# Two expert-mixture block loops: sixteen blocks an iteration instead of four

## The chip, the cores and the metric

The kernel runs on one core of a Trainium2 chip. The metric is device time in microseconds of one execution. Before the change three runs took 3334.97, 3336.09 and 3340.61 us; the median is 3336.09 us. The engines have their own instruction streams and meet only through semaphores: PE (TensorE, with its weight loads shown as PEld), DVE (VectorE), ACT (ScalarE), POOL (GpSimd) and SP (SyncE, which here issues most DMAs).

## The reference

Two transformer-like blocks over 1024 tokens of width 1024, all in float32. Each ends in a mixture of experts, and only these two matter here:

- First mixture: 32 experts, each token goes to 2 of them. Each expert is `silu(x @ w_gate) * (x @ w_up) @ w_down`, with 1024x256, 1024x256 and 256x1024 weights. The result is weighted and summed by token.
- Second mixture: 64 experts, each token goes to 8 of them, the same form of expert, and a shared expert computed elsewhere.

Tokens are sorted by expert at run time, so how many blocks of 128 rows are filled is known only to the running program. The router's choice gives that count.

## The kernel before, in words

The program is a sequence of phases: input projection and a gated recurrence, attention, a merge, routing, the first mixture, a gather of its results, a second mixer, routing, the second mixture, and a final layer norm. Both mixtures are the same function, `experts`.

A block is 128 rows gathered from memory by token. In the first mixture it is two halves of 64 rows, each half of one expert; in the second it is four quarters of 32 rows, each of one expert. PE computes all parts of a block at once, one under the other in the array, so each part needs its weights in its own place: part 0 reads the weights where they landed, DVE (and ACT in the second mixture) copies those of the others into staging tiles (`st_gu`, `st_dn`).

For block `i`, PE's `step(i)` does, in this order: look up the block's expert, wait for the staged weights, the gate and up matmuls (lines 1977 and 1982, 8 chunks of each part, each shown as two matmuls), transpose the hidden rows of block `i-1` (`turn_hidden`, 1995), transpose the rows of block `i+1` (`turn_rows`, 1963), and the down matmuls of block `i-1` (`finish`, 2010 and 2015). DVE copies the transposed hidden rows (2113), multiplies gate by up (2115), copies the turned rows (2117), stages the gate and up weights of block `i+1` (2099), and the down weights of block `i` (2107). ACT computes silu (2062), stages its share (2046, 2054) and moves the result out of PSUM (2070, 2076). POOL gathers rows (1893) and, in the second mixture, adds the results into memory by an indirect DMA (1914). SP loads the experts' weights, 3 MB for each expert, as PE frees their slots; its loop is not touched.

The count of filled blocks, `n`, is read into a register. The first blocks (three, on POOL four) are written out. Then a loop with a fixed number of iterations, enough for the largest possible count, holds four blocks, each behind a test `i < n` (PE), `i <= n` (DVE, ACT) or `i <= n + 1` (POOL). The tests are nested: where one fails, the engine jumps past all blocks that are left in the body, to the loop's end (line 1819, on POOL 1940), and from there back to the loop's start. So an iteration with no filled block is a failed test (1822, on POOL 1943) and the loop's own branch. The greatest count is NB = 32 in the first mixture and 112 in the second, so the loop runs 8 and 28 iterations. After it PE turns and finishes the last block (1993, 1999, 2010), and POOL waits for the last additions and then lets SP load the sums (lines 1946 to 1956, then 1878 and 1881).

Of the kernel before, what the change touches and what calls it, by code (L numbers as in the profile page):

```python
# [281 lines left out]
def lru(nc, A, G, spare, sum_d, y_d, wcol, wgate, w_low, ps):  # L282
# [9 lines left out]
    with ph.ctx:  # L292
# [25 lines left out]
        COL = LRU_COL  # L318
        GROUPS = 5
        ANGLES = ROPE // 2 + 3 + 2 * 8  # L320
# [3 lines left out]
        def _(sp):  # L324

            sp.dma_start(w_low, w_in[:, :, 2 * D:2 * D + Q_LORA + KV_LORA + ROPE]).then_inc(G.low_in, 16)
            with sp.Fori(0, NBLK - 1) as b:
                for k in range(3):
                    sp.wait_ge(group_ready, b * GROUPS + k + 1)
                    sp.dma_start(wcol[:, k], w_in[:, :, bass.ds((b + 1) * LRU_W + COL[k], LRU_W)]).then_inc(w_in_sem[k], 16)  # L330
                sp.wait_ge(group_ready, b * GROUPS + GROUPS)
                for k, src in enumerate((wa_d, wx_d)):
# [16 lines left out]
        def _(pe):  # L349
# [27 lines left out]
            with pe.Fori(0, NBLK // 2) as j:  # L377
                for u in range(2):
                    b = j * 2 + u
                    for k in range(GROUPS):  # L380
                        m = u * GROUPS + k

                        pe.wait_ge(group_taken, 1 + j * (2 * GROUPS) + max(m - 1, 0))
                        if k < 3:
# [1380 lines left out]
def experts(nc, G, E, NB, W, rows_d, out_d, loaded, stage, work, by_slot=False, more=None, then=()):  # L1765
# [6 lines left out]
    with ph.ctx:  # L1772
# [35 lines left out]
            "silu_done hid_ready h_turned h_ready y_ready share_in share_ready y_taken y_out0 y_out1 rows_summed "  # L1808
            "act_g_staged act_d_staged")
        x_in, y_out = G.xb_in, [y_out0, y_out1]  # L1810
        GROUPS = (NB + 1) // 4
        block = ph.ctx.enter_context(nc.Block())

        def steps(eng, step, own_last=False):

            n = eng.value_load(G.used, min_val=1, max_val=NB)
            for i in range(3):
                step(i, i % 2, 0)
            with eng.Fori(0, GROUPS) as j, ExitStack() as within:
                for u in range(4):  # L1820
                    i = j * 4 + (3 + u)
                    within.enter_context(eng.If(i < n) if own_last else eng.If(i <= n))
                    step(i, (3 + u) % 2, j * 32 + (16 + u // 2 * 16))
            return n

        @block.sync
# [56 lines left out]
        @block.gpsimd  # L1883
        def _(pool):
            g = nc.gpsimd

            def gather(b, slot):

                g.tensor_copy(idx[:, slot:slot + 1], G.slot_tok[:, bass.ds(b, 1)]).then_inc(idx_ready, 1)
                pool.wait_ge(idx_ready, 2 * b - 3)  # L1890

                g.tensor_tensor(mark[:, slot:slot + 1], G.tok[:, 0:1], G.tok[:, 0:1], ALU.add).then_inc(idx_ready, 1)
                g.indirect_dma_start(xb[:, slot, :], None, rows_d, bass.IndirectOffsetOnAxis(
                    ap=idx[:, slot:slot + 1], axis=0)).then_inc(x_in[slot], 16)

            def keep_share(b, slot, landed):

                pool.wait_ge(x_in[slot], landed)
                for a in range(L):
                    e = pool.value_load(G.blk_e[0:1, a, bass.ds(b, 1)], min_val=0, max_val=E - 1)  # L1900
                    last = g.tensor_copy(share[:, a, slot:slot + 1], xb[:, slot, bass.ds(e + D, 1)])  # L1901
                last.then_inc(share_in, 1)

            def scatter(b, slot, landed, others):

                pool.wait_ge(y_taken, b + 2)
                if landed is not None:
                    pool.wait_ge(y_out[slot], landed)
                g.tensor_copy(idx_y[:, slot:slot + 1], G.slot_row[:, bass.ds(b, 1)]).then_inc(idx_y_ready, 1)
                pool.wait_ge(idx_y_ready, 2 * b + 1)  # L1910
                if others is not None:
                    pool.wait_ge(y_out[1 - slot], others)
                g.tensor_tensor(mark_y[:, slot:slot + 1], G.tok[:, 0:1], G.tok[:, 0:1], ALU.add).then_inc(idx_y_ready, 1)
                g.indirect_dma_start(out_d, bass.IndirectOffsetOnAxis(ap=idx_y[:, slot:slot + 1], axis=0),  # L1914
                                     y[:, slot, :], None, compute_op=ALU.add).then_inc(y_out[slot], 16)

            n = pool.value_load(G.used, min_val=0, max_val=NB)
            if not by_slot:  # L1920
                keep_share(0, 0, 16)
            for i in range(1, 4):
                pool.wait_ge(x_turned, i)
                if not by_slot:
                    pool.wait_ge(share_in, i)
                gather(i + 1, (i + 1) % 2)
                if not by_slot:
                    if i >= 2:
                        scatter(i - 2, i % 2, None, 16 if i == 3 else None)
                    keep_share(i, i % 2, i // 2 * 16 + 16)  # L1930
            def later(i, slot, rounds):
                pool.wait_ge(x_turned, i)
                if not by_slot:
                    pool.wait_ge(share_in, i)
                gather(i + 1, 1 - slot)
                if not by_slot:
                    scatter(i - 2, slot, rounds + 16, rounds + (16 + 16 * slot))
                    keep_share(i, slot, rounds + 48)

            with pool.Fori(0, GROUPS) as j, ExitStack() as within:  # L1940
                for u in range(4):
                    i = j * 4 + (4 + u)
                    within.enter_context(pool.If(i <= n + 1))
                    later(i, u % 2, j * 32 + u // 2 * 16)

            pool.wait_ge(x_in[0], (n + 4) // 2 * 16)
            pool.wait_ge(x_in[1], (n + 3) // 2 * 16)
            pool.wait_ge(y_out[0], (n + 1) // 2 * 16)
            pool.wait_ge(y_out[1], n // 2 * 16)
            if not by_slot:  # L1950
                pool.wait_ge(x_ready, n + 2)
                pool.wait_ge(g_staged, n * (PIECES * N_DVE) + 2 * PIECES * N_DVE)
                pool.wait_ge(d_staged, n * N_DVE + N_DVE)
                pool.wait_ge(act_g_staged, n * 2 + 4)
                pool.wait_ge(act_d_staged, n + 1)
                pool.sem_inc(rows_summed, 1)

        @block.tensor
        def _(pe):
# [59 lines left out]
            start_at_one(pe, y_ready)  # L2019
            turn_rows(0, 0, 16)  # L2020
            n = steps(pe, step, True)

            pe.wait_ge(gu_ready, n)
# [11 lines left out]
        def _(a):  # L2035
# [46 lines left out]
            if ON_ACT:  # L2082
                stage_gate_up(0)
            steps(a, step)

        @block.vector
        def _(v):
# [40 lines left out]
            v.wait_ge(x_turned, 1)  # L2128
            d.tensor_copy(x_t, x_ps[:]).then_inc(x_ready, 1)  # L2129
            steps(v, step)  # L2130


# [729 lines left out]
def program(nc, A, out):  # L2862
# [10 lines left out]
    with ExitStack() as ctx:  # L2873
# [18 lines left out]
        with ExitStack() as moe:  # L2892
            moe_state(nc, moe, G, K1, E1, D, 2)
            expert_state(nc, G, W1, A["w_gate"], A["w_up"], A["w_down"])
            logits = moe.enter_context(nc.sbuf_tensor("logits_1", [P, T, GROUPS1 + E1], F32))
            with nc.sbuf_tensor("yb", [P, C, S], F32) as yb:
                G.yb = yb
                G.x2 = second[:]
                G.gate_in = [nc.alloc_semaphore(f"gate_in{i}") for i in range(2)]
                with nc.sbuf_tensor("w_gate", [P, 2, C, D // 4], F32) as w_gate:  # L2900
                    attention(nc, A, G, qk_d, v_d, mask_d, w_gate)
                    merge(nc, A, G, rows1_d, logits[:], w_gate)

            G.w_gu = moe.enter_context(nc.sbuf_tensor("w_gu_1", [P, W1, 2, C, F_EXP], F32))
            G.w_dn = moe.enter_context(nc.sbuf_tensor("w_dn_1", [P, W1, FC, D], F32))
            G.h, G.u = second, first
            route1(nc, A, G, logits[:])
            dispatch(nc, G, K1, E1, NB1, rows1_d)
            with nc.sbuf_tensor("work_1", [P, 1, D], F32) as work:
                experts(nc, G, E1, NB1, W1, rows1_d, y1_d, W1, first[:], work[:], by_slot=True)  # L2910

        with ExitStack() as moe:
# [35 lines left out]
            with nc.sbuf_tensor("more_2", [P, 5, D], F32) as more:  # L2948
                experts(nc, G, E2, NB2, W2, rows2_d, sum_d, W_EARLY, first[:], second[:], more=more[:], then=[
                        (ln[:, 0], A["ln2_g_2"]), (ln[:, 1], A["ln2_b_2"])])  # L2950
# [16 lines left out]
```

## Time and profile before

| | us |
|---|---|
| median of three runs | 3336.09 |
| span of the profiled execution, first to last instruction | 3331.2 |
| PE busy | 3055.5 (92%) |
| DVE busy | 1832.3 (55%) |
| ACT busy | 1125.1 (34%) |
| POOL busy | 550.3 (17%) |
| first mixture, first gate matmul to last down matmul | 1397.3 to about 1700 |
| second mixture, first gate matmul to last down matmul | 2391.3 to about 3274 |

The page gives no time of the profiled execution beyond its span; the median of the runs is 4.9 us above that span, which is what lies before the first and after the last instruction, with the scatter of the runs. Busy shares are means over all phases. Times in a row are microseconds from the start of the span unless the row says ns. PEq (or PEldq), DVEq, ACTq and POOLq are the engines' sequencers, which read the instructions, wait, branch and issue; an engine works through what its sequencer has queued.

### The profile page before, as it was taken

How to read it: one execution, taken by the hardware profiler on the slowest of the kernel's cores; microseconds unless marked ns; L12 is line 12 of the kernel's file. 1: busy time of each engine (PE TensorE's matmuls, PEld its weight loads, DVE VectorE, ACT ScalarE, POOL GpSimd, SP SyncE). 2: the span in 40 equal slices, each digit the busy share in tenths (PEclk: the TensorE clock that was granted, in tenths of full speed). 3: DMA queues.
4: the chain of work that ended last, by engine and by line, in shares of the span. 5: the costliest groups of instructions: out<-in, count | busy, mean ns of one | idle time of the engine just before them, and what ended most of it. 6: DMA issues, size and time to landing. Idle time of an engine off the chain costs nothing. (4 is left out here: it accounts for less than half of the span.)

```text
span 3331.2 us, 54837 instructions
## 1 busy us (share of the span) xinstructions
PE 3055.5 (92%) x17983; PEld 1496.7 (45%) x17984; DVE 1832.3 (55%) x3122; ACT 1125.1 (34%) x1385; POOL 550.3 (17%) x908
## 2 busy tenths in 40 slices
PE   8999989996999999499979998898899999999992
PEld 4444445553666444333337776344333333333330
DVE  3322244444777212444456775335388888788886
ACT  2222133333555100111113341121155555555554
POOL 1100000000000000011130000000155555455552
PEclk9999999997999999699979999998899999999996
DMA  6221021114231210699950011102397999899985
GB/s 238 93 97 44 0 89 51 51 51 98 52 77 52 76 71 32 246 387 421 421 191 26 25 38 66 67 32 86 155 333 241 353 378 371 269 333 321 316 261 183
DMA packets 177423, 557.32 MB, mean 167 GB/s; under 512 B 17436, under 2 KB 91776, under 8 KB 140160
## 3 DMA queue, kind: packets, MB, share of 16 engines
q1 hardware_dynamic: 140384, 424.31, 33.4%
q0 software_dynamic: 31968, 118.90, 13.1%
q10 hardware_dynamic: 4968, 12.74, 1.0%
q8 instruction: 64, 1.05, 0.1%
q14 instruction: 39, 0.32, 0.0%
HBM read 455.93 MB, written 99.98 MB: 167 GB/s over the span
## 5 line engine op out<-in xcount | busy, mean ns | idle before, releaser
L1977 PE MATMUL gu_ps<-w_gu,more 128*32 x1152 | 512.2, 598 | 17.2 <-DVE more L2129 7.7
L1982 PE MATMUL gu_ps<-h,more 128*32 128x512 f32 x1152 | 512.5, 598 | 0.0
L1982 PE MATMUL gu_ps<-second,more 128*32 128x512 f32 x1152 | 512.5, 598 | 0.0
L1982 PE MATMUL gu_ps<-more 128*32 128x512 f32 x1152 | 512.5, 598 | 0.0
L2010 PE MATMUL y_ps<-w_dn,hid_t 128*32 (+1 forms) x768 | 351.0, 600 | 4.4 <-DVE more L2117 2.4
L2015 PE MATMUL y_ps<-h,hid_t 128*32 128x512 f32 (+1 forms) x768 | 351.5, 601 | 0.0
L357 PE MATMUL front<-second,wcol 128*128 128x512 f32 x768 | 330.4, 592 | 4.8 <-ACTq L65 2.4
L2046 ACT ACTIVATE second<-w_gu 128x2048 f32 x148 | 275.0, 1905 | 120.8 <-issue 85.9
L2099 DVE COPY h<-w_gu 128x1024 f32 (+1 forms) x348 | 265.8, 770 | 77.9 <-issue 46.9
L1540 POOL COPY moe_idx<-moe_slot_tok 128x1 int32<-128x1 int32 x4 | 0.6, 189 | 1809.2 <-DVE moe_slot_tok L1708 1809.2
L1977 PEld LDWEIGHTS gu_ps<-w_gu,more 128*32 128x32 f32 x1152 | 121.7, 110 | 374.2 <-issue 374.1
L2015 PE MATMUL y_ps<-second,hid_t 128*32 128x512 f32 x1152 | 263.2, 598 | 0.0
L357 PEld LDWEIGHTS front<-second,wcol 128*128 128x128 f32 x768 | 145.8, 190 | 188.5 <-issue 188.5
L2099 DVE COPY more<-w_gu 128x1024 f32 x296 | 204.0, 689 | 0.0
L2062 ACT ACTIVATE act_g<-gu_ps 128x256 f32<-128x256 f32 x98 | 37.6, 384 | 449.9 <-PE gu_ps L1982 446.7
L1977 PE MATMUL gu_ps<-w_gu,work 128*64 x384 | 175.4, 611 | 10.3 <-DVE h L2099 7.6
L1914 POOL DMA_INDIRECT token_sums<-h,idx_y x72 | 177.6, 2466 | 13.6 <-issue 10.2
L1901 POOL COPY share<-moe_xb 128x1 f32 x296 | 168.5, 981 | 45.3 <-issue 45.3
L1982 PE MATMUL gu_ps<-h,work 128*64 128x512 f32 x384 | 175.4, 611 | 0.0
L2010 PEld LDWEIGHTS y_ps<-w_dn,hid_t 128*32 128x32 f32 (+1 forms) x768 | 82.4, 117 | 189.8 <-issue 186.7
L2113 DVE COPY hid_t<-h_ps 128x256 f32<-128x256 f32 x96 | 40.8, 425 | 224.2 <-PE h_ps L1995 224.2
L2054 ACT ACTIVATE second<-w_dn 128x2048 f32 x73 | 138.9, 1902 | 0.0
(483 smaller groups left out, 5942.2 us busy)
## 6 DMA issues: line engine op xcount, KB each, us to landing
w_gu<-in_w_gate_dram SPq DMA_DIRECT2D x96, 1024.0 KB, 11.8
w_gu<-in_w_up_dram SPq DMA_DIRECT2D x96, 1024.0 KB, 15.4
w_dn<-in_w_down_dram SPq DMA_DIRECT2D x96, 1024.0 KB, 15.0
wcol<-in_w_in_dram SPq DMA_DIRECT2D x12, 1024.0 KB, 5.3
qk_by_head<-stage SPq DMA_DIRECT2D x32, 384.0 KB
qk<-qk_by_head SPq DMA_DIRECT2D x16, 768.0 KB
expert_rows<-h ACTq DMA_DIRECT2D x24, 512.0 KB
w_gu<-in_w_in_dram SPq DMA_DIRECT2D x20, 512.0 KB, 4.5
```

The lines of the kernel that those rows point to most:

```text
L357: last = nc.tensor.matmul(ps[:, slot, c, h * BANK:(h + 1) * BANK], wcol[:, k, kc, c * P:(c + 1) * P], G.u[:, kc, h * BANK:(h + 1) * BANK], ...
L1901: last = g.tensor_copy(share[:, a, slot:slot + 1], xb[:, slot, bass.ds(e + D, 1)])
L1914: g.indirect_dma_start(out_d, bass.IndirectOffsetOnAxis(ap=idx_y[:, slot:slot + 1], axis=0), y[:, slot, :], None, compute_op=ALU.add).then ...
L1977: nc.tensor.matmul(gu_ps[0:SIZE, slot], x_t[:, c, 0:SIZE], w_gu[:, bass.ds(ws, 1), :, c, :].rearrange("p o g n -> p (o g) n"), start=c == ...
L1982: last = nc.tensor.matmul(gu_ps[at, slot], x_t[:, c, at], st_gu[a][:, :, c, :], start=c == 0, stop=c == C - 1)
L2010: nc.tensor.matmul(y_ps[0:SIZE, cs], hid_t[:, c, 0:SIZE], w_dn[:, bass.ds(ws, 1), c, cs].rearrange("p o n -> p (o n)"), start=c == 0, stop ...
L2015: last = nc.tensor.matmul(y_ps[at, cs], hid_t[:, c, at], st_dn[a][:, c, cs], start=c == 0, stop=c == FC - 1)
L2046: s.activation(st_gu[1][:, :, cs, :], w_gu[:, bass.ds(ws, 1), :, cs, :].rearrange("p o g c n -> p (o g) c n"), ACT.Copy).then_inc(act_g_st ...
L2054: s.activation(st_dn[1].rearrange("p c n -> p (c n)"), w_dn[:, bass.ds(e % W, 1)].rearrange("p o c n -> p (o c n)"), ACT.Copy).then_inc(ac ...
L2062: s.activation(act_g[:], gu_ps[:, slot, 0, :], ACT.Silu).then_inc(silu_done, 1)
L2099: d.tensor_copy(st_gu[a][:, :, cs, :], w_gu[:, bass.ds(ws, 1), :, cs, :].rearrange("p o g c n -> p (o g) c n")).then_inc(g_staged, 1)
L2113: d.tensor_copy(hid_t[:], h_ps).then_inc(h_ready, 1)
```

## The change

The body of each of the loops holds sixteen blocks (`U`) instead of four, each still behind its own nested test. The number of iterations becomes the least that covers the largest count: 2 for NB = 32 and 7 for NB = 112. The semaphore values that depend on the iteration are scaled (`j * 32` becomes `j * (U * 8)`, which is `j * 128`). What a block does is the same, and so is the order of blocks. PE, DVE, ACT and POOL all take the new body.

```diff
-        GROUPS = (NB + 1) // 4
+        U = 16
+        GROUPS = -(-(NB - 2) // U)
...
             with eng.Fori(0, GROUPS) as j, ExitStack() as within:
-                for u in range(4):
-                    i = j * 4 + (3 + u)
+                for u in range(U):
+                    i = j * U + (3 + u)
                     within.enter_context(eng.If(i < n) if own_last else eng.If(i <= n))
-                    step(i, (3 + u) % 2, j * 32 + (16 + u // 2 * 16))
+                    step(i, (3 + u) % 2, j * (U * 8) + (16 + u // 2 * 16))
...
             with pool.Fori(0, GROUPS) as j, ExitStack() as within:
-                for u in range(4):
-                    i = j * 4 + (4 + u)
+                for u in range(U):
+                    i = j * U + (4 + u)
                     within.enter_context(pool.If(i <= n + 1))
-                    later(i, u % 2, j * 32 + u // 2 * 16)
+                    later(i, u % 2, j * (U * 8) + u // 2 * 16)
```

## Rows read from the trace of the kernel before

**Rows 1.** Groups of the page: line, engine, operation, tiles, count, busy us, mean ns.
```profile
L1914 POOL DMA_INDIRECT token_sums<-h,idx_y x72 | 177.6, 2466 | 13.6 <-issue 10.2
...
expert_rows<-h ACTq DMA_DIRECT2D x24, 512.0 KB
```

**Rows 2.** Stretches in the second mixture: start:end, length, each engine's busy us, clock, DMA.
```profile
2475.00:2523.00 48.00, 47.91 (x432) 17.09 (x428) 39.76 (x65) 27.72 (x21) 24.85 (x40) 1.00 0.89 289
...
2885.30:2897.10 11.80, 11.71 (x106) 4.25 (x106) 8.19 (x14) 7.05 (x6) 5.88 (x10) 1.00 0.98 327
```

**Rows 3.** Waits from 2475 to 3256: us in total, times, longest.
```profile
PE gu_ps L1977 <- DVE more L2099: 3.9, 7, 2.5
...
DVE hid_t L2113 <- PE h_ps L1995: 77.0, 65, 2.6
```

**Rows 4.** DMA queues that carry instructions, 2380 to 2475: packets, MB, share.
```profile
q8 instruction: 6, 0.10, 0.4%
q14 instruction: 6, 0.05, 0.1%
```

**Rows 5.** The first of these queues, 2475 to 3265.
```profile
q8 instruction: 1, 0.02, 0.0%
```

**Rows 6.** Line 1819 on PE, 3244 to 3249: count, ns min/median/max, first and last start.
```profile
L1819 PEldq COMPARE_BRANCH  x1: 222/222/222, 3245.4 to 3245.4; - x1
```

**Rows 7.** PE in order of time: start, us, idle before in brackets.
```profile
3247.01 0.59 PE L2010 MATMUL y_ps<-w_dn,hid_t 128*32 x1
...
3247.44 0.59 PE L2010 MATMUL y_ps<-w_dn,hid_t 128*32 x1
...
3247.99 0.61 PE L1977 MATMUL gu_ps<-w_gu,more 128*32 x1
```

**Rows 8.** The same view where PE waited in mid-loop.
```profile
1508.01 0.64 PE L1977 MATMUL gu_ps<-w_gu,work 128*64 x1 [1.42 <-DVE h L2099]
...
1535.38 1.11 PE L1977 MATMUL gu_ps<-w_gu,work 128*64 x1 [3.46 <-DVE h L2099]
...
2899.89 1.05 PE L1977 MATMUL gu_ps<-w_gu,more 128*32 x1 [2.48 <-DVE more L2099]
```

**Rows 9.** Stretches just after those three waits, columns as in group 2.
```profile
2899.88:2903.50 3.62, 3.62 (x20) 0.94 (x24) 3.59 (x7) 0.78 (x1) 3.47 (x6) 0.56 1.01 423
...
1535.38:1541.30 5.92, 5.92 (x16) 1.77 (x18) 2.07 (x2) 0.00 (x0) 0.00 (x0) 0.51 1.03 430
...
1508.02:1512.00 3.98, 3.98 (x20) 1.46 (x22) 2.06 (x2) 0.00 (x0) 0.00 (x0) 1.00 1.02 420
```

**Rows 10.** DMAs by form: count, KB each, median us from issue to landing.
```profile
w_gu<-in_w_gate_dram SPq DMA_DIRECT2D x96, 1024.0 KB, 11.8
...
wgate<-in_lru_wa_dram SPq DMA_DIRECT2D x4, 256.0 KB, 2.8
```

**Rows 11.** Line 1819 on PE, 3257 to 3266.
```profile
L1819 PEldq COMPARE_BRANCH  x11: 83/214/216, 3257.6 to 3265.2; - x11
```

**Rows 12.** The chain that ended last, in order of time: start, us, what.
```profile
3265.16 1.03 DVE second L2107
...
3268.51 1.06 PE y_ps L2010
```

**Rows 13.** Lines 1940, 1914 (one instance, then all its landings) and 1956 on POOL.
```profile
L1940 POOLq COMPARE_BRANCH  x11: 47/53/58, 3279.7 to 3285.8; - x11
...
L1914 POOL DMA_INDIRECT token_sums<-h,idx_y x1: 1608/1608/1608, 3277.1 to 3277.1; - x1
...
DMA to landing us min/median/max: 6.9/8.0/11.1
...
L1956 POOLq EVENT_SEMAPHORE  x1: 43/43/43, 3286.8 to 3286.8; - x1
```

**Rows 14.** Line 1819 on PE at the end of the first mixture, 1688 to 1692.
```profile
L1819 PEldq COMPARE_BRANCH  x3: 83/214/216, 1689.3 to 1690.8; - x3
```

**Rows 15.** DVE in order of time at the same place.
```profile
1692.43 1.23 DVE L2107 COPY h<-w_dn 128x2048 f32 x1 [0.36 <-PE y_ps L2015]
```

## The prediction

> **What bounds the kernel now.** I read the stretches of the second mixture first: of 48.0 us PE is busy 47.91 and DVE 39.76, and one block takes some 11.8 us with 106 matmuls and as many weight loads [rows 2]. The waits agree: in 781 us PE waited 3.9 us for weights that DVE stages, DVE waited 77.0 us for PE [rows 3]. So in the loops every microsecond in which PE has nothing queued is a microsecond of the kernel, and the other engines have over 1 us of slack a block. The second mixture adds 72 blocks' results into memory and the first stores 24 [rows 1], so n is 72 and 24.
>
> Next I read the loop's own cost. At the edge near 3245 the loop's branch, 222 ns on PE's sequencer, starts at 3245.4 [rows 6], the last down group at 3247.44, the next gate group at 3247.99 [rows 7]. Inside a phase the groups are 0.43 us apart (3247.01 to 3247.44), across the edge 0.55. [...]
>
> [...]
>
> **The change part by part.** It adds no arithmetic; it changes how often the engines branch and how far.
>
> (a) Edges removed. Filled blocks after the written-out three: 21 and 69. Before, they take 6 and 18 iterations, so 5 and 17 edges that lead to a filled block; after, 2 and 5 iterations, so 1 and 4 edges. In the second mixture 13 go, at 0.12 us: **-1.6 us**. For the first I take nothing; it is at most 4 x 0.12 = 0.5.
>
> (b) Edges that become long. The body is now sixteen blocks, by the rate of [rows 4] some 16 packets of 16 KB, 256 KB, where the rows show no more than four blocks, 64 KB, being kept. I take it that it doesn't fit. Then at each of the 5 edges the start of the body is gone and PE's sequencer stops for one fetch, S. Forward, in order, the next packet has some 12 us to arrive; the first pass shows that this costs nothing that can be seen.
>
> The size of S isn't in the trace. The nearest row is the shortest load of the same shape: 256 KB over 16 DMA engines is 16 KB on each, 2.8 us from issue to landing while little else moved [rows 10]. Above it stands a weight load of 1 MB in 11.8 us, in a stretch in which the DMA engines are 0.89 to 1.03 busy [rows 10, 2, 9]. Below, a fetch begun early could be hidden: 0. I take 3.5 us, the first with one more packet's queueing, and keep 2 to 6 for the range.
>
> The idle time isn't all. [...] After 2.48 us, 20 matmuls took 3.62 us where five groups of four at 0.43 take 2.15: 1.5 lost. After 3.46 us, 16 took 5.92 where at the rate after the short wait (20 in 3.98) they take 3.2: 2.7 lost. With S = 3.5 the idle time is about 3.5, and the slow stretch costs 2.6. One edge: 3.5 + 2.6 = 6.1; five: **+30.5 us**.
>
> The same stop falls on DVE, ACT and POOL, whose bodies grow fourfold too. I cost it at nothing: they come to their edges while PE is stopped or in the gate matmuls behind the stop, and DVE already waits 77.0/65 = 1.2 us a block for PE [rows 3] with a staging copy still running. If that cover is gone, DVE exposes at most S less 1.2, some 2 us on 5 edges, 10 us.
>
> [...]
>
> (c) The loop's end in the second mixture. PE now runs 10 empty iterations, from the branch at 3257.6 to the one at 3265.2 [rows 11]: 0.76 us each, and line 1993 follows. After the change there are 2, 1.5 us, but the failed test jumps over eleven blocks (one fetch) and the loop's branch jumps back (another): 3257.6 + 7.0 + 1.5 = 3266.1, 0.9 later. Were nothing fetched, PE would be there at 3259, but the last down matmuls, at 3268.51, need DVE, which staged until 3266.2 and then copies the hidden rows [rows 12]; at most 1.6 us could be won. I take +0.9. POOL's 10 empties lie on the path behind its last addition: 3279.7 to 3285.8, 0.61 each, release at 3286.8 [rows 13]. With 2 empties and two fetches it leaves at 3279.7 + 1.2 + 7.0 = 3287.9, +2.1. Without fetches the addition's landing takes over: 3277.1 + 6.9 = 3284.0, some 2 us won. I take +2.1.
>
> (d) The end of the first mixture. Two empties go (1689.3 to 1690.8 [rows 14]), one far jump comes: +2.0 on PE, of which DVE's copy to 1693.7 [rows 15] hides about half: **+1 us**.
>
> (e) Weights. PE's stops let loads in flight land; of the 3.9 us of waits [rows 3] I take back 1.5.
>
> Sum: -1.6 + 30.5 + 0.9 + 2.1 + 1.0 - 1.5 = +31.4 us. On the profiled span of 3331.2 us this gives 3362.6; the median of the runs lies 4.9 us above the span, so **3367 us**, 0.9% slower.
>
> **The rivals.**
>
> A. *The body still fits, or the start of the body is fetched ahead of the jump* (not slower). For it: one packet in 790 us shows a store that works well, and its size isn't shown. Against: four times as much code as the rows show kept. Then (a) -1.6, PE's end -1.6, POOL's end -2.0, nothing else: -5 us, 3331, within 0.2%. The point is S = 0.7 us: five edges and POOL's two jumps, 7 S, against the 5 us won. A gain over 0.2% (6.7 us) would need more than this trace offers.
>
> B. *Short stops that don't slow the clock.* For it: 1.42 us idle left it at 1.00, and 2.48 us is already the longer side. With S = 2: 5 x 2 = 10, ends -1 together, -1.6: +7 us, 3343.
>
> C. *Long stops.* For it: the DMA engines are 0.9 to 1.0 busy in this loop, and an addition takes 8.0 us and a weight load 11.8 to land there [rows 13, 10]. With S = 6 and 4 us of slow matmuls: 50, ends +10, -3: +57 us, 3393; with DVE's stops uncovered some more.
>
> **How the numbers follow.** About 0.2% is what a measurement of this kernel can tell from no change. Forecast with S from 2.5 to 5: 0.58, 3355 to 3385. A 0.17, of which 0.05 beyond 0.2%; B 0.15, one third of it under 0.2%; C 0.10. Slower: 0.58 + 0.10 + 0.10 = 0.78; same: 0.12 + 0.05 = 0.17; faster 0.05. The range leaves out A's centre and the top of C: 3338 to 3388.
>
> **What would show it.** Right: q8 carries some 16 packets for each iteration of the second mixture, 60 or more in it instead of 7; the gate matmuls behind blocks 18, 34, 50 and 66 (and 18 in the first mixture) start 3 to 4 us late, with the sequencer stopped after line 1819's branch, and run at half clock; other blocks keep 11.8 us; POOL has 2 empties with gaps of about S. Wrong: edges without a gap (A), gaps with the clock at 1.00 (B), gaps between other blocks, where straight code isn't fetched in time, or on DVE with PE waiting for staged weights.

## The result, and the profile after

The changed kernel takes 3401.8 us (median of 5 runs, 3391.5 to 3409.5), the kernel before 3337.4 us beside it (5 runs): 1.0191 times as long, 95% interval 1.0174 to 1.0208. It is slower, as forecast, and by twice as much: +64 us where +31 stood, outside the range of 3338 to 3388. The profiled execution is the shortest of the five; its span grew from 3331.2 to 3389.6 us, +58.4, and the account below is of these 58 us. The five runs of the changed kernel are 18 us apart and those of the kernel before 6 us; no trace shows where the longer ones lose the rest.

First the page of the changed kernel. Its line numbers are one higher than before from line 1819 on: the branch of the loops is L1820 now, the gate and up matmuls L1978 and L1983.

```profile
span 3389.6 us, 54396 instructions
...
q8 instruction: 147, 2.41, 0.3%
q14 instruction: 142, 1.16, 0.1%
...
L1978 PE MATMUL gu_ps<-w_gu,more 128*32 x1152 | 522.8, 607 | 39.9 <-issue 21.7
L1983 PE MATMUL gu_ps<-h,more 128*32 128x512 f32 x1152 | 519.0, 604 | 5.8 <-issue 5.8
...
w_gu<-in_w_gate_dram SPq DMA_DIRECT2D x96, 1024.0 KB, 10.7
```

The queue q8 carries 147 packets instead of 64 over the whole span; the experiments below show that it brings TensorE's code, and q14 that of the other engines. TensorE was idle for 21.7 us ahead of gate matmuls with the note "issue", that is, while nothing that the profile shows held it up. In the stretch of [rows 5], 2475 to 3265, where q8 brought one packet before, it brings now:

```profile
q8 instruction: 66, 1.08, 0.5%
```

Next, the loop's branch on TensorE's sequencer at the four edges of the second mixture (count, then min/median/max in ns, first and last start). It took 222 ns [rows 6]:

```profile
L1820 PEldq COMPARE_BRANCH  x4: 5938/5994/6683, 2628.1 to 3242.3; - x4
```

The edge at 2628 in order of time on TensorE, the same place of the loop as [rows 7] (start, us, what, idle before in brackets):

```profile
2630.16 0.59 PE L2011 MATMUL y_ps<-w_dn,hid_t 128*32 x1
...
2635.81 1.05 PE L1978 MATMUL gu_ps<-w_gu,more 128*32 x1 [5.03 <-issue]
...
2636.66 1.06 PE L1978 MATMUL gu_ps<-w_gu,more 128*32 x1
...
2639.41 1.01 PE L1983 MATMUL gu_ps<-h,more 128*32 128x512 f32 x1 [1.68 <-issue]
...
2639.54 1.06 PE L1978 MATMUL gu_ps<-w_gu,more 128*32 x1
...
2642.10 0.62 PE L1978 MATMUL gu_ps<-w_gu,more 128*32 x1
...
2642.55 0.59 PE L1978 MATMUL gu_ps<-w_gu,more 128*32 x1
```

There are two stops, not one. From the last down group to the first gate group 5.65 us pass instead of 0.55. Two gate groups later TensorE stands again: 2636.66 to 2639.54 is 2.88 us, where a slow group takes 0.85 and a fast one 0.43. Its sequencer shows the same: at each of these four edges it ran 11 instructions past the loop's head and then none for 2.5 to 4.2 us. TensorE's own second idle time is 1.7, 1.4, 2.2 and 0.5 us.

The same edge as three stretches, each from the first gate matmul of one block to that of the next (columns as in [rows 2]): the block that ends in the first stop, the one with the second, and an ordinary one.

```profile
2618.76:2635.81 17.05, 12.02 (x108) 4.24 (x107) 14.77 (x26) 10.35 (x8) 9.46 (x14) 0.99 1.02 386
2635.81:2652.95 17.14, 15.26 (x106) 5.88 (x107) 4.93 (x8) 4.10 (x4) 3.10 (x8) 0.82 0.60 184
2652.95:2664.79 11.84, 11.84 (x106) 4.24 (x107) 9.93 (x17) 6.00 (x5) 6.28 (x10) 1.00 0.91 286
```

The reader can read off the whole price of an edge here. TensorE's idle time is 17.05 less 12.02, 5.0 us, and 17.14 less 15.26, 1.9 us. The same 106 matmuls were busy for 15.26 us instead of 11.84 at a granted clock of 0.82: 3.4 us more. Most of this is the clock, which fell behind the first stop: from 2635.8 to 2642.1 it was 0.50, with TensorE busy for 4.6 us at 0.85 a group instead of 0.43, so that half of it, 2.3 us, is lost. The other 1.1 us lies in the same block and is not explained by the clock; below, "the clock's share" is the whole 3.4. Together 10.3 us, and two blocks took 34.2 us instead of 23.7.

The four pairs of the second mixture are 34.2, 34.5, 35.4 and 34.1 us long, 43.4 us over 8 x 11.85. The pair of the first mixture is 33.2, +9.5 (its second idle time is 2.7 us). So 53 of the 58 us lie at five edges. By stages, each mixture from its first gate matmul to its last down group: first mixture +8.8, between the mixtures -0.9, second mixture +46.0 (877.2 to 923.2), what follows it +3.2, and 1.3 ahead of the first.

That the DMAs became faster (a gate weight lands in 10.7 us instead of 11.8 [rows 10]) brings nothing: while TensorE stands, nobody needs them.

The end of the kernel, as the chain that ended last has it (start, us, what). L1941 is GpSimd's loop branch, L1957 its release, the place of [rows 13]:

```profile
3334.46 0.06 POOLq L1944
...
3334.66 5.10 issue
3339.82 0.05 POOLq L1941
3339.88 2.89 issue
...
3344.78 0.05 POOLq L1957
```

From its last addition to the release GpSimd now takes 10.1 us where it took 7.1: the jump over ten unused blocks costs 5.1 and the jump back 2.9, and eight empty iterations at 0.61 are saved.

### The profile page after: what moved, and what is told of

Same layout as the page of the kernel before. It is cut to its first block and busy times, and to the rows that moved or that the text cites. A ratio compares the mean times of both kernels' runs of the same rounds, so it can differ in the third digit from the quotient of the medians.

```text
span 3389.6 us, 54396 instructions
## 1 busy us (share of the span) xinstructions
PE 3070.6 (91%) x17983; PEld 1502.4 (44%) x17984; DVE 1831.4 (54%) x3122; ACT 1125.5 (33%) x1385; POOL 548.3 (16%) x908
## 5 line engine op out<-in xcount | busy, mean ns | idle before, releaser
L1978 PE MATMUL gu_ps<-w_gu,more 128*32 x1152 | 522.8, 607 | 39.9 <-issue 21.7
L1983 PE MATMUL gu_ps<-h,more 128*32 128x512 f32 x1152 | 519.0, 604 | 5.8 <-issue 5.8
L1983 PE MATMUL gu_ps<-second,more 128*32 128x512 f32 x1152 | 523.1, 607 | 0.0
L1983 PE MATMUL gu_ps<-more 128*32 128x512 f32 x1152 | 519.1, 604 | 0.0
L1978 PEld LDWEIGHTS gu_ps<-w_gu,more 128*32 128x32 f32 x1152 | 122.7, 112 | 380.0 <-issue 379.7
L1978 PE MATMUL gu_ps<-w_gu,work 128*64 x384 | 174.8, 609 | 19.3 <-DVE h L2100 9.4
L1983 PE MATMUL gu_ps<-h,work 128*64 128x512 f32 x384 | 174.8, 609 | 0.0
## 6 DMA issues: line engine op xcount, KB each, us to landing
w_gu<-in_w_gate_dram SPq DMA_DIRECT2D x96, 1024.0 KB, 10.7
w_gu<-in_w_up_dram SPq DMA_DIRECT2D x96, 1024.0 KB, 13.8
w_dn<-in_w_down_dram SPq DMA_DIRECT2D x96, 1024.0 KB, 10.3
```

The source lines that it names most:

```text
L1978: nc.tensor.matmul(gu_ps[0:SIZE, slot], x_t[:, c, 0:SIZE], w_gu[:, bass.ds(ws, 1), :, c, :].rearrange("p o g n -> p (o g) n"), start=c == ...
L1983: last = nc.tensor.matmul(gu_ps[at, slot], x_t[:, c, at], st_gu[a][:, :, c, :], start=c == 0, stop=c == C - 1)
```

## The experiments

All compare with the kernel before on the same chip. Where a cost is given in us for a whole kernel it is the ratio's share of about 3335 us. Traces are of one execution each, so stage times carry the scatter of the runs. The theory after the result: *TensorE keeps more than four blocks' code but not sixteen; a jump back to code that is gone stops it twice, once for the packet that holds the loop's head and once for the next, and the clock falls.* The rivals: the other engines' stops, the larger code itself, and the length of the jump. The edits all go through one helper, a function that opens the loop, and the cuts below give its arguments in short; where U_PE and U_REST are given, they are the blocks an iteration of TensorE and of all other engines (before: 4, 4; the change: 16, 16). The helper shifts the lines again: the loop's branch is L1826 (L1830 with the late hint), the gate and up matmuls are L1985 and L1990, the hidden rows are copied in L2121 and the weights staged in L2107.

**TensorE alone, and the others alone.**

```
U_PE, U_REST = 16, 4      # e1_pe16
U_PE, U_REST = 4, 16      # e2_rest16
```

> Sixteen blocks an iteration on PE alone; DVE, ACT and POOL keep four. My theory: all that is lost is lost where PE's own sequencer stands still at its 5 long edges, so nearly the whole of the change's 58 us is here: 45 to 60 us slower than before, two stops behind each edge (about 5 us, then 2.5 to 3.5). Rival: the stops of the other three engines carry a part; then this kernel loses clearly less than the change, 20 to 40 us.

> The other half: DVE, ACT and POOL take sixteen blocks an iteration, PE keeps four. My theory: their stops at the edge (4 to 5 us in the trace of the change) stand mostly beside PE's matmuls, but PE is no longer stopped there itself, so what exceeds the slack of some 1 to 2 us a block shows: 0 to 15 us slower, 3 us an edge at most. Rival: these stops are what PE waited for; then 25 us or more slower.

With TensorE alone at sixteen: 3389.1 us, 1.0160 (1.0143 to 1.0177), +53 us. Its branches take 6.1 to 7.9 us at every edge. q14 carries 2 packets from 2475 to 3265 and q8 carries 65. The second mixture takes 932 us in the profiled execution, which is the longest of the five runs (3403.0 us). TensorE's stop alone makes most of the loss, as expected.

The others alone at sixteen: 3361.8 us, 1.0082 (1.0065 to 1.0098), +27 us by this ratio and +29 as the difference of the medians. Here my theory missed, and the rival had the size. Now q8 carries 1 packet from 2475 to 3265 and q14 carries 81. TensorE's branch takes 223 ns as before. VectorE in order of time behind its edge, and the two places at which TensorE then waited:

```profile
2635.08 1.21 DVE L2115 COPY second<-w_dn 128x2048 f32 x1
2638.58 0.42 DVE L2121 COPY hid_t<-h_ps 128x256 f32<-128x256 f32 x1 [2.29 <-issue]
...
2643.87 0.69 DVE L2107 COPY h<-w_gu 128x1024 f32 x1 [3.41 <-SPq L1837]
```

```profile
2639.41 0.61 PE L2018 MATMUL y_ps<-w_dn,hid_t 128*32 x1 [1.16 <-DVE hid_t L2121]
2645.46 1.06 PE L1985 MATMUL gu_ps<-w_gu,more 128*32 x1 [2.41 <-DVE more L2107]
```

VectorE's sequencer passed its branch at 2633.3 and ran on at 2638.4. A second hole of 3.3 us follows at 2640.0, between two reads of the expert table; it is a stop of the sequencer too, though the row names SP. TensorE waits 1.2 us for the hidden rows and 2.4 for a weight that was staged late, and the granted clock is 0.79 from 2641 to 2648. At each of the four edges of the second mixture two blocks take 28.9 to 29.6 us instead of 23.7, which is 22 of its 23 us.

So 53 us for the one and 27 us for the other don't add up to the change's 64: while TensorE stands for 5 us of its own, the others' stops are hidden for the most part. Whether the 11 us between 53 and 64 are theirs isn't shown: the two intervals just overlap, and the two kernels with the hint, below, speak against it.

**The others alone, with the hint.** The argument `hint_back_edge` puts one more instruction, BRANCH_PREFETCH_HINT, at the top of each iteration, ahead of the branch. In the second mixture's loop it took 31 to 41 ns on ScalarE and 39 to 50 on VectorE, 7 times each.

```
U_PE, U_REST = 4, 16
nc.Fori(0, trips, engines=..., hint_back_edge=(engine in (DVE, Activation, Pool)))
```

> TensorE keeps four blocks an iteration; VectorE, ScalarE, GpSimd and the rest take sixteen, with the fetch hint at the top of each iteration on these three. Without the hint this form cost +29 us, with 5 us stops of VectorE, ScalarE and GpSimd at each edge. Theory (these stops alone make the +29 us): the branches are short and the whole is within 0 to +8 us of the kernel before. Rival (the larger bodies cost by something else, 8 KB packets in the way of loads or more instructions a block): +20 us or more though the branches are short.

3340.3 us, 1.0015 (1.0005 to 1.0025), +5 us instead of +27. VectorE's branch at the same edge:

```profile
L1826 DVEq COMPARE_BRANCH  x1: 86/86/86, 2630.8 to 2630.8; - x1
L1826 DVEq BRANCH_PREFETCH_HINT  x1: 39/39/39, 2631.4 to 2631.4; - x1
```

The sequencer goes on 0.6 us after the branch, where it took 5.1 without the hint. As expected: the bodies are as large as in the kernel at +27 us, and the stops are gone. q14 carries fewer packets too, 47 instead of 81 from 2475 to 3265; the kernel with no edge at all, below, brings 60 on q8 and 50 on q14 there and loses nothing. No block of an edge is long any more.

**The hint on all engines, at the top of the iteration and late in it.**

```
U_PE, U_REST = 16, 16; hint_back_edge=True                     # e3_hint
U_PE, U_REST = 16, 16; the hint is placed ahead of block 15     # e9_hint_late
```

> [...]
3387.0 us, 1.0155 (1.0138 to 1.0171), and 3385.4 us, 1.0148 (1.0132 to 1.0165). Both theories had expected much less, +5 to +20 and +3 to +25 us; the sizes are nearer to the rivals'. In the first mixture TensorE's branch took 0.42 and 0.51 us instead of 6.1, in the second 5.3 to 6.7 as without a hint. In the first mixture the second stop stayed, 2.2 us in both runs, with the slow matmuls behind it: one block of 16.3 and 15.9 us instead of a pair of 33.2. That pair's other block is back at 11.8. In the first mixture the late hint ran on TensorE at 1618.2 and the branch at 1630.1, and q8 brought two packets from 1618 on, at 1618.2 and 1625.3, before it; the change's trace has only the one at 1616.2 there. In the second mixture the late hint ran 12 us ahead of the branch:

```profile
L1825 PEldq BRANCH_PREFETCH_HINT  x1: 54/54/54, 2612.1 to 2612.1; - x1
```

```profile
L1830 PEldq COMPARE_BRANCH  x1: 5812/5812/5812, 2624.4 to 2624.4; - x1
```

In that time q8 brought one packet, at 2617.5, the one due by order, and none for the loop's head; the next came at 2627.9, 3.5 us after the branch began. My theory that the fetched head is overwritten again is wrong for this edge: it is not fetched. The two runs show one thing more. With the hint at the top no other engine stopped at an edge between used blocks. With the late hint VectorE stopped for 4.7 to 5.3 us, ScalarE for 4.8 to 5.2 and GpSimd for 5.2 to 6.1 in the second mixture, though each had run its hint 11 to 13 us ahead. Still the two kernels are equal within their intervals, 1.0155 and 1.0148: beside TensorE's stop I can find no cost of the others'. What keeps TensorE from fetching in the second mixture, when the same hint works for it in the first, is open, and so is why the late hint fails the others in the second.

**The loop's head at the start of a 16 KB packet**, on TensorE only, for the second stop.

```
U_PE, U_REST = 16, 16; head_slot={PE: 0}
```

> Sixteen blocks on all engines, and PE's loop starts in the first place of a 16 KB packet instead of wherever it falls. My theory: the second stop behind each edge comes because the jump lands near the end of a packet, whose rest is used up in 1.5 us, before the next one has come. Here a whole block's code follows the jump: the first stop of 5 us stays, the second is gone, 10 to 18 us less than the change: 40 to 50 us slower than before. Rival: the second stop is one of data (staged weights) or of the other engines; then it stays, and so do 58 to 64 us.

3384.3 us, 1.0145 (1.0129 to 1.0162), +48 us as the theory had it, and the second mixture takes 917.2 us instead of 923.2 in the profiled executions. The block behind the jump of the same edge, from its first gate matmul on (columns as above):

```profile
2640.60:2656.00 15.40, 15.19 (x110) 4.71 (x114) 3.98 (x8) 4.36 (x4) 2.17 (x8) 0.81 0.69 195
```

(The stretch ends 0.3 us into the next block.) TensorE is idle for 0.2 us in it instead of 1.9: the second stop is gone, at all four edges. The first one is longer, 6.9 to 7.2 us at the branch instead of 5.9 to 6.7. Two packets follow each other on q8 here before the sequencer goes on, at 2634.9 and 2635.7. So the place of the head in its packet makes the second stop. My reading is that in the change the head lies deep in its packet, an estimated 11 instructions of the sequencer from its end by the count above, and that the sequencer ran out of it before the next packet had come, at 2637.0. The clock's share stays: the pairs are still 31.5 to 33.2 us long.

**How large a body fits.**

```
U_PE, U_REST = 6, 6       # e5_u6
U_PE, U_REST = 8, 8       # e6_u8
```

> Six blocks an iteration on all engines. TensorE's body is then about 97 KB of code by the counts of the changed kernel's trace (16 KB a block). Theory (TensorE stops at an edge because its loop body is larger than what it keeps, and then nothing of the head is there): a body of six still fits, no edge of TensorE is late, so its branch at the second mixture's edges takes about 0.22 us as in the kernel before, and all between -3 and +2 us of the kernel before (fewer edges, the same empty blocks). Rival (the stop comes from the mere distance of the back jump or from the other engines' 8 KB packets): branches of 4 us and more at the edges, and +30 us or more.

> Eight blocks an iteration on all engines, about 130 KB of TensorE code a body. Theory (a body larger than what TensorE keeps stops at every edge): 10 or 11 edges of about 10.6 us each as in the changed kernel, so +80 to +110 us, slower than the change with its 16 blocks. Rival (the body of eight still fits, or only its last part is lost): 0 to +10 us, branches short.

Six blocks, as the theory had it: 3333.6 us, 0.9995 (0.9986 to 1.0004), branches of 223 ns, no long pair, 3 packets on q8 from 2475 to 3265. Eight: 3399.3 us, 1.0193 (1.0177 to 1.0208). In the second mixture each iteration brings 9 packets again, and all eight edges between used blocks stop TensorE for 4.5 to 6.6 us; in the first, the branch stays short:

```profile
L1826 PEldq COMPARE_BRANCH  x2: 230/241/252, 1531.3 to 1631.5; - x2
```

```profile
L1826 PEldq COMPARE_BRANCH  x1: 6507/6507/6507, 3048.0 to 3048.0; - x1
```

The number of blocks is the same; the amount of code is not. Between two edges TensorE runs some 1950 instructions in the second mixture and 1150 for eight blocks in the first (2310 for sixteen, which do stop). So what counts in these runs is the amount of code, not the jump's length in blocks: the body that brings 9 packets of 16 KB is fetched anew each time, the one of 6 blocks (1465 instructions, three quarters as much) isn't, with 3 packets in 790 us. Half the body gives twice the edges: 61 us over eight pairs is 7.7 an edge, against 10.8 in the change. That is under the +80 to +110 that I expected, which took the change's price for each edge. Here TensorE has no second stop, and the blocks behind the jump have only the clock's share (13.2 to 14.8 us instead of 16.4 to 18.0).

VectorE stops too with eight blocks, at all eight edges of the second mixture, for 4.5 to 6.3 us. With six blocks it doesn't (0.3 us). One of its stops:

```profile
L1826 DVEq COMPARE_BRANCH  x1: 72/72/72, 2637.4 to 2637.4; - x1
L1826 DVEq FUSED_REGOPS  x1: 62/62/62, 2642.9 to 2642.9; - x1
```

This run has both, and what VectorE's stops would cost here alone wasn't measured.

**No edge at all.** One iteration that holds all the blocks that there can be.

```
U_PE, U_REST = NB - 2, NB - 2
```

> One iteration on all engines: all the blocks that there can be in a row, behind nested tests, with no edge between two used blocks. Theory (the change's loss is all at the edges, and code that is read in order costs nothing): -6 to +4 us of the kernel before; every block takes 23 to 24 us, no long pair; what may be left is one late jump over the unused blocks at the end of each mixture. Rival (fetching 16 KB of code a block slows TensorE or the weights' loads all along): +15 us or more, spread over the blocks.

3333.5 us, 0.9991 (0.9981 to 1.0000). In the stretch of [rows 5]:

```profile
q8 instruction: 60, 0.98, 0.5%
```

Nearly as many packets as in the change, and most blocks take 11.8 to 12.5 us, with a median of 11.9 as before. This is the run that clears the larger code: 60 fetches in order cost nothing, the jumps at five edges cost 53 us.

**Iterations from the used count.** It changes what follows the last used block.

```
nc.Fori(0, (n if own_last else n + 1) // 4, ...)     # GpSimd: (n + 1) // 4
```

> Four blocks an iteration as in the kernel before, but the number of iterations is worked out from the used count, so that no iteration runs empty. It changes only what follows the last used block of each mixture. Theory (the eleven empty iterations of the second mixture's end delay the last engines a little): -2 to -5 us, less if the end is set by the last block's additions and store. Rival: -1 to +1 us.

3333.5 us, 0.9995 (0.9986 to 1.0004). The stage behind the last down group is 59.9 us instead of 62.7, but the whole can't be told from no change.

**The two together**, all blocks in a row on TensorE and four an iteration from the used count on the others:

> A candidate put together from two earlier runs: TensorE has all blocks in a row in one iteration (no edge at all), the other engines keep four blocks an iteration with the number of iterations worked out from the used count. Either alone measured 0.9991 and 0.9995 of the kernel before. Theory: the two act in different places (the edges of TensorE; the empty iterations of the others at the end of each mixture), so -3 to -6 us. Rival: neither moves what ends last, and the 0.9991 was spread: -2 to +2 us.

3337.5 us, 1.0015 (1.0006 to 1.0024), slower by 5 us than the kernel before, where the parts alone stood at 0.9991 and 0.9995; theory and rival both missed. The second mixture took 885.3 us; no block is over 13.8 us but for one that is long before too, so it is spread. Why is open. The best version is the single long iteration at 0.9991, which beats the change by 2% and the kernel before by at most 0.2%.

## Why the prediction was wrong

- *What bounds the kernel*: right. Each microsecond of TensorE's idle time was one of the kernel.
- *The body doesn't fit* (b): right, with sixteen packets forecast and 17 found an iteration.
- *The length of the stop, S*: wrong. I took 3.5 us from a 2.8 us load [rows 10]; TensorE stood for 5.0 to 5.7 at the edges of the second mixture and 4.5 at that of the first (the branch took 5.9 to 6.7 instead of 0.2; the queued matmuls hid about 1 us). The packet itself shows why a load's time is no measure: it starts only 3.5 to 4.3 us after the branch, takes 1 us, and the sequencer goes on about 1.3 us later. The range of 2 to 6 held it.
- *One fetch an edge*: wrong, and no bound covered it. I counted one stop for the head and had the next packet arrive "forward, in order" within 12 us. After the jump back the next packet starts only 8.5 to 9.3 us after the branch, and TensorE stands a second time: +1.9 us at the edge shown, 0.5 to 2.7 over the five. With the head moved to the start of a packet it stands 0.2 us there.
- *The clock*: near, 3.4 us of longer busy time against the 2.6 that I took from the stretches of [rows 9], with their clocks of 0.56 and 0.51; 2.3 of the 3.4 can be laid to the granted clock of 0.50. It fell behind the first stop and stayed low through the second.
- Together an edge costs 10.6 us instead of 6.1: (b) is 53 us instead of 30.5. That is 22 of the 27 us that the profiled span is off.
- *The others' stops at nothing*: the profiled 58 us leave no room for them, though the 11 us between this kernel and the one with TensorE alone at sixteen stay unexplained. It holds only in this change. The cover that I named, TensorE's own stop, is what hides them. Without it they cost 27 us, not the 10 that I gave as bound: I allowed VectorE one stop of S less its slack, and it has two; the late weight slows TensorE's clock too (0.79 from 2641 to 2648).
- *Edges removed* (a), -1.6, and *weights* (e), -1.5: neither can be found. The second mixture is 46.0 longer and its edges explain 43.4.
- *The loop's end* (c): +3.0 for the two, +3.2 measured; TensorE's part was nearly nothing (its far jump took 0.4 us and its jump back 6.1, 7.5 in all where ten empties took 7.7) and GpSimd's more than forecast. *The end of the first mixture* (d): +1.0 against -0.9 for all between the mixtures, nothing.
- *The rivals*: A and B are refuted by the gaps at the edges. C, long stops with S = 6 at 3393 us, was the nearest and had 0.10. For it I had named the busy DMA engines. They can't be the main reason: the packet takes 1 us, and at the loop's end, where their share was 0.25, TensorE's jump back still took 6.1 us. What fills the 3.5 us before a packet starts is open.

## What to carry to other kernels

Before a loop is unrolled further, add up the instructions of its body on each engine, not its blocks. With a TensorE body of four blocks an edge cost 0.1 us here, with six the branch took the same 223 ns, and there was nothing to win (0.9995); with eight and sixteen each edge cost some 8 to 11 us, so that unrolling a little too far (1.0193) was worse than unrolling all the way (0.9991). Look for a second stop behind a jump (1.9 us in the change, 0.2 with the loop's head at the start of a packet, none with eight blocks), add what the clock loses (3.4 us behind these two stops), and ask for each engine's stop who hides it: the others' stops cost nothing that I can find beside TensorE's, and 27 us without it.

## What the runs showed of the hardware

- At the edges of the changed kernel's second mixture, where each iteration brings 17 packets of code on q8, a jump back stops TensorE's sequencer for 5.9 to 6.7 us, VectorE's for 4.8 to 5.3, ScalarE's about 5 and GpSimd's 4.0 to 5.3, though the packet takes 1.0 us (16 KB on q8) or 0.3 (8 KB on q14).
- TensorE loops over 1465 instructions without a stop (six blocks) and stops with 1950 (eight). VectorE stops with 374 between two edges (eight) and not with 282 (six), ScalarE with 380 (sixteen) and not with 192 (eight), GpSimd with 619 (sixteen) and not with 311 (eight). All three stop with far fewer instructions than the 1465 that TensorE loops over.
- The hint at the top of the iteration took VectorE's, ScalarE's and GpSimd's stops away at every edge (VectorE's went on 0.6 us after the branch instead of 5.1), and TensorE's in the first mixture (0.42 us instead of 6.1) but not in the second (5.4 to 6.7). Placed 11 to 13 us ahead of the branch it helped no engine in the second mixture (5.3 to 6.6 us on TensorE, 4.7 to 5.3 on VectorE).
- In the change, a stop of 5 us that is followed by one of 1.9 leaves the matmuls 3.4 us longer busy; the granted clock was 0.50 for 6.3 us from the first of them on, and 0.82 over the block.
